# An encoder layer on eight cores: two turned blocks on TensorE instead of by DMA, loads of x on another queue, and weights in runs of 512 numbers

## The chip, the cores and the metric

The kernel runs on 8 cores of one Trainium2 chip. The batch of 16 sequences is split over the cores, two sequences each; the cores share nothing and don't speak to each other. The metric is the device time of the slowest core in microseconds (us).

## The reference

One layer over x (16 sequences of 2048 positions, 1024 channels), cut to what matters here:

```python
a = rmsnorm(h, g_mix); z = a @ w_in                  # q | k | v | zu | zv
attn_o = windowed_gqa(q, k, v, sink)                 # 8 heads, 128-blocks n-1, n, n+1
sgu_o  = chunked_sgu(zu, zv, ...)                    # 128x128 mixing of positions, 8 groups
merged = concat(rmsnorm(attn_o), rmsnorm(sgu_o))
h = h + merged @ w_out
gate, val = split(rmsnorm(h, g_ffn) @ w_up)          # 2 x 2816 columns
h = h + (gelu(dwconv3(gate)) * val) @ w_down
h = h + (p @ w_ple_proj) * sigmoid(rmsnorm(h, g_ple) @ w_ple_gate)
return rmsnorm(h, g_final)
```

## The kernel before

A core has 4096 rows: 32 blocks of 128 rows, or 16 pairs of 256. The work is written out as one list of jobs (`order()`: the lists `FIRST`, `STEADY`, `LAST`, then a loop over windows of 256 rows), and every engine goes through this one list in order and does its own part of each job. So an engine that waits in a job holds back all that it has later in the list.

The mixing part, for a block n: KV, Q (projections of a pair from xT, x turned on the host), SC, MASK, PV (attention), UVZ, LN_A, LN_B, MIX (gating of positions), NORM_ATT and NORM_SGU (ScalarE squares and sums, POOL scales the rows into `mrg`), T (a DMA transpose from SP's queue turns `mrg` into `mT`), OUT (TensorE multiplies `mT` by `wout`, VectorE adds the rows of x), STORE_H (SP stores the sum to `hmid` in DRAM), LOAD_X (SP loads the next rows of x into the ring of eight buffers). STATS and DIAG give the scales of the rows of x from the sums of squares.

Then the gated MLP by windows: LOAD_A loads rows of `hmid` into `hA`, NORM_A scales them, TURN turns them by DMA transpose into `cT`; the jobs U (w, ci), ci = 0 to 21, make 128 gate and 128 value columns each, with the conv taps on ScalarE and VectorE; U_END multiplies; DN is the product with `w_down`; NORM_P, TD, G, P3, SQ_OUT and FINAL are the embedding gate and the last norm. The first U jobs of window 0 stand among the last mixing jobs, in `LAST`:

```python
("NORM_A", 3), ("TURN", 2), ("TURN", 3), ("LOAD_DN", 0), ("LOAD_DN", 1), ("T", 30), ("OUT", 29), ("STORE_H", 29),
("MIX", 31), ("NORM_SGU", 31), ("LOAD_UP", 5, 0), ("LOAD_UP", 5, 1), ("U", 0, 0), ("OUT", 30), ("STORE_H", 30),
("T", 31), ("U", 0, 1), ..., ("U", 0, 3), ("U_END", 0, 2), ("OUT", 31), ...
```

In window 0, LOAD_R, LOAD_PT come ahead of U 0,10, NORM_A 4 and 5 ahead of U 0,14 and 0,18, LOAD_WG ahead of U 0,16, and SCALE_UP5 k (VectorE scales two slices of the last group of `w_up`, which U 0,19 to 0,21 use) behind U 0,10 + k.

All weights, xT and pT are float32 in DRAM and cast to bfloat16 by DMAs that POOL issues (the queue q0 of the profile, "software_dynamic"). `w_up` comes in six groups of two parts (gate, value), `w_down` in three pieces, each partition's part of a load lying in one run in DRAM. The plain loads and stores and the transposes leave from SP (q1, "hardware_dynamic"). `w_up` groups 0 to 4 are loaded in the mixing part, one part a pair of blocks, and scaled there by POOL (SCALE_UP).

Of the kernel before, what the change touches and what calls it, by code (L numbers as in the profile page):

```python
# [23 lines left out]
D = 1024  # L24
# [3 lines left out]
NBLK = NTOK // 128  # L28
# [46 lines left out]
TENSOR = ("KV", "RB", "Q", "SC", "PV", "UVZ", "MIX", "OUT", "U", "DN", "G", "P3")  # L75
# [110 lines left out]
def banks_of(jobs):  # L186

    at, turn = {}, 0
    for j in jobs:
        if j[0] in ("Q", "DN", "G") and j[2] == 1:  # L190
            at[j] = at[j[0], j[1], 0]
        elif j[0] in TENSOR:
            at[j] = 2 * (turn % 4)
            turn += 1
    return at
# [15 lines left out]
def build_nc():  # L211
    nc = bass.Bass("TRN2", target_bir_lowering=False, dynamic_dma_scratch_size=SCRATCH)

    def din(name, shape):
        return nc.dram_tensor(name, list(shape), F32, kind="ExternalInput").ap()

    x_d = din("x", [NTOK, D])
    xT_d = din("xT", [NPAIR, 128, 8 * PW])
# [5 lines left out]
    wup_d = din("w_up", [128, 16 * DFF])  # L224
    wdn_d = din("w_down", [128, NFC * D])
    wpg_d = din("w_pg", [128, 8 * D])
# [173 lines left out]
    with ExitStack() as st:  # L400
        def sem(name):
            return st.enter_context(nc.semaphore(name))


        x_in = [sem(f"x_in{k}") for k in range(8)]
        mT_in = [sem(f"mT_in{k}") for k in range(2)]
# [17 lines left out]
        k_made, v_made, rb_made, q_made, sc_made, pv_made, uvz_made, mix_made, out_made, gate_made, val_made, dn_made, g_made, p3_made = [  # L424
            sem(n) for n in ("k_made v_made rb_made q_made sc_made pv_made uvz_made mix_made out_made gate_made "
# [6 lines left out]
        va_ones, wkv_scaled, wq_scaled, wz_scaled, wout_scaled, up5_scaled, wg_scaled, bias_hi, bias_df, bias_lo, rb_copied, v_scaled, q_scaled, masked, den_done, rden_done, ao_done, ln_stats, ln_mv, ln_a, nn_done, sgo_done, h_added, halo_done, tap_left, tap_right, u_done, r_added, s_done, r_done, f_done = [  # L432
            sem(n) for n in ("va_ones wkv_scaled wq_scaled wz_scaled wout_scaled up5_scaled wg_scaled bias_hi bias_df bias_lo rb_copied v_scaled "
                             "q_scaled masked den_done rden_done ao_done ln_stats ln_mv ln_a nn_done sgo_done h_added halo_done "
# [3 lines left out]
            sem(n) for n in ("consts_set var_done rs_done rsh_done x_stats dg_done ln_rstd aos_done sgs_done up_scaled cb_done db_done o_rstd").split()]  # L438

# [9 lines left out]
        def tensor_program(pe):  # L449
# [9 lines left out]
            for job in jobs:  # L459
# [77 lines left out]
                elif name == "MIX":  # L537
# [72 lines left out]
        def scalar_program(act):  # L610
            q = Passed(act)

            def square_x(i):
                for bb in range(2):
                    n = 2 * i + bb
                    q.wait_ge(x_in[n % 8], 16 * (n // 8 + 1))
                    q.wait_ge(x_squared, n)
                    act.activation(junk, x_r[n % 8], AF.Square, accum_out=ss[:, 0, n:n + 1]).then_inc(x_squared)
# [95 lines left out]
        def vector_program(dve):  # L714
            q = Passed(dve)
            for job in jobs:
# [105 lines left out]
                elif name == "MIX":  # L822
# [74 lines left out]
        def gpsimd_program(pool):  # L897
# [45 lines left out]
            def load_xT(i):  # L943
                if i >= 4:
                    q.wait_ge(uvz_made, 2 * i - 6 if i < 6 else 2 * i - 2)
                pool.dma_start(xT_of(i), xT_d[i].rearrange("p (k t) -> p k t", k=8)).then_inc(xT_in[i if i < 4 else i % 2], 16)

            def rows(dram, k0, k1, n):
                return dram[:, k0 * n:k1 * n].rearrange("p (k n) -> p k n", n=n)

            for job in jobs:
                name = job[0]
                if name == "SETUP":
# [29 lines left out]
                elif name == "LOAD_UP":  # L983
                    gi, part = job[1], job[2]
                    c0, G = UPG[gi]
                    o = c0 * 2048 + part * G * 1024
# [4 lines left out]
                    pool.dma_start(up[gi, part], wup_d[:, o:o + G * 1024].rearrange("p (k n) -> p k n", k=8)).then_inc(up_in[gi, part], 16)  # L991
# [53 lines left out]
        def sync_program(sp):  # L1045
# [7 lines left out]
            for job in jobs:  # L1053
                name = job[0]
                if name == "SETUP":
# [17 lines left out]
                elif name == "T":  # L1073
# [69 lines left out]
def _host_layout(inp):  # L1143
# [11 lines left out]
    ups = []  # L1155
    for (c0, G) in UPG:
        for part in range(2):
            o = part * DFF + c0 * 128
            ups.append(kp(w_up[:, o:o + G * 128]))

    def pk(vec):
# [17 lines left out]
        "w_up": np.ascontiguousarray(np.concatenate(ups, axis=1)),  # L1179
        "w_down": kp(inp["w_down"][0]), "w_pg": kp(inp["w_ple_gate"][0]), "w_pp": kp(inp["w_ple_proj"][0]),  # L1180
# [25 lines left out]
```

## Time and profile before

| | |
|---|---|
| median of 3 runs | 1581.21 us (1579.33 to 1585.79) |
| the profiled execution | 1582.4 us, span 1580.9 us (core 2, the slowest) |
| spans of the eight cores | 1559.6, 1578.2, 1580.9, 1570.8, 1560.1, 1578.4, 1566.6, 1580.6 us |
| TensorE busy | 1460.5 us, 92% of the span |
| VectorE, ScalarE, POOL busy | 892.4, 709.7, 428.6 us |
| cast queue q0 | 8528 packets, 36.49 MB, 14.4% of 16 engines |
| plain queue q1 | 125472 packets, 110.40 MB, 26.3% of 16 engines |

All is from the slowest core unless another is named. Matmul ends are modelled, so a busy TensorE is not one at its peak. The share of a queue is the time that its packets took, over the time of all 16 DMA engines.

### The profile page before, as it was taken

How to read it: one execution, taken by the hardware profiler on the slowest of the kernel's cores; microseconds unless marked ns; L12 is line 12 of the kernel's file. 1: busy time of each engine (PE TensorE's matmuls, PEld its weight loads, DVE VectorE, ACT ScalarE, POOL GpSimd, SP SyncE). 2: the span in 40 equal slices, each digit the busy share in tenths (PEclk: the TensorE clock that was granted, in tenths of full speed). 3: DMA queues.
4: the chain of work that ended last, by engine and by line, in shares of the span. 5: the costliest groups of instructions: out<-in, count | busy, mean ns of one | idle time of the engine just before them, and what ended most of it. 6: DMA issues, size and time to landing. Idle time of an engine off the chain costs nothing.

```text
span 1580.9 us, 32445 instructions; the slowest of 8 cores (1559.6 to 1580.9 us)
## 1 busy us (share of the span) xinstructions
PE 1460.5 (92%) x10735; PEld 974.6 (62%) x10840; DVE 892.4 (56%) x1730; ACT 709.7 (45%) x1303; POOL 428.6 (27%) x804
## 2 busy tenths in 40 slices
PE   4688999999827899999999999999999999999996
PEld 3444555555415585766857667586775857768572
DVE  2675666666624474654746556474564745647464
ACT  3655666666712252443525335263342534425242
POOL 3344777777630111111102111021010111100101
PEclk9899999999968999999999999999999999999998
DMA  9846778776386902141322303223132131411022
GB/s 185 150 92 151 162 172 170 166 172 151 117 152 132 212 12 74 45 105 26 86 61 58 104 15 97 61 58 99 20 97 61 52 88 31 104 35 51 22 57 67
DMA packets 134165, 148.98 MB, mean 94 GB/s; under 512 B 105552, under 2 KB 107760, under 8 KB 131952
## 3 DMA queue, kind: packets, MB, share of 16 engines
q1 hardware_dynamic: 125472, 110.40, 26.3%
q0 software_dynamic: 8528, 36.49, 14.4%
q8 instruction: 90, 1.47, 0.4%
q14 instruction: 75, 0.61, 0.2%
HBM read 124.62 MB, written 33.55 MB: 100 GB/s over the span
## 4 chain that ended last, share of the span: by engine, by line
PE 64%; DMA 11%; issue 8%; DVE 7%; POOL 5%; ACT 4%; SPq 1%; DVEq 0%; POOLq 0%; ACTq 0%
PE ps L587 19%; PE ps L578 15%; PE ps L574 14%; PE ps L596 7%; DMA x<-x 4%; PE ps L535 3%; DMA mT<-mrg 3%; PE ps L557 3%; DMA wq<-w_q 1%; DVE t L854 1%; DVE hR L884 1%; DVE sg L881 1%; DMA hA<-hmid 1%; DMA hmid<-x 1%; ACT sg L707 1%
## 5 line engine op out<-in xcount | busy, mean ns | idle before, releaser
L574 PE MATMUL ps<-cT,upg 128*128 128x258 bf16 x2816 | 374.2, 274 | 4.9 <-DVE upv L740 3.1
L578 PE MATMUL ps<-cT,upv 128*128 128x256 bf16 x2816 | 364.9, 272 | 4.2 <-DVE uT L869 4.0
L587 PE MATMUL ps<-dn,uT 128*128 128x512 bf16 x1376 | 304.7, 379 | 1.7
L574 PEld LDWEIGHTS ps<-cT,upg 128*128 128x128 bf16 x2816 | 275.0, 98 | 48.9 <-issue 5.5
L685 ACT ACTIVATE t<-ps,convp 128x256 f32<-128x256 f32 x352 | 196.3, 562 | 240.7 <-PE ps L574 232.3
L578 PEld LDWEIGHTS ps<-cT,upv 128*128 128x128 bf16 x2816 | 272.8, 97 | 43.9 <-issue 8.2
L903 POOL TENSOR_SCALAR ss<-ss 128x1 f32<-128x1 f32 (+1 forms) x112 | 21.6, 193 | 935.0 <-ACT sg L711 396.0
L587 PEld LDWEIGHTS ps<-dn,uT 128*128 128x128 bf16 x1408 | 137.7, 98 | 162.8
L854 DVE SCALAR_TENSOR_TENSOR t<-ps,convp,t 128x256 f32<-128x256 f32 x352 | 169.6, 482 | 107.5 <-ACT t L685 107.1
L856 DVE SCALAR_TENSOR_TENSOR t<-ps,convp,t 128x256 f32<-128x256 f32 x352 | 170.3, 484 | 38.7 <-DVE t L854 2.3
L692 ACT ACTIVATE ge<-t 128x256 bf16<-128x256 f32 x352 | 144.0, 409 | 58.1 <-DVE t L856 55.0
L707 ACT ACTIVATE sg<-ps 128x1024 f32<-128x1024 f32 x32 | 32.8, 1024 | 280.4 <-PE ps L596 280.2
L557 PE MATMUL ps<-wout,mT 128*128 128x512 bf16 x495 | 118.0, 386 | 37.6 <-DMA mT<-mrg 34.8
L869 DVE TENSOR_TENSOR uT<-ge,ps 128x256 bf16<-128x256 bf16 x352 | 144.7, 411 | 6.7 <-ACT ge L692 6.5
L875 DVE TENSOR_TENSOR hR<-ps,hR 128x1024 f32<-128x1024 f32 x32 | 39.2, 1225 | 149.4 <-PE ps L587 149.4
L535 PE MATMUL ps<-wz,xT 128*128 128x512 bf16 x485 | 114.0, 380 | 4.1 <-ACT gvu L654 1.4
L596 PE MATMUL ps<-wg,dT 128*128 128x512 bf16 x496 | 114.9, 379 | 0.8
L557 PEld LDWEIGHTS ps<-wout,mT 128*128 128x128 bf16 x512 | 49.5, 99 | 98.4 <-issue 44.4
L647 ACT ACTIVATE E<-ps,rsx 128x1024 bf16<-128x1024 f32 x92 | 99.8, 1108 | 19.2 <-PE ps L510 16.3
L881 DVE SCALAR_TENSOR_TENSOR sg<-sg,ps 128x1024 f32<-128x1024 f32 x32 | 39.1, 1221 | 105.0 <-ACT sg L707 105.0
L786 DVE TENSOR_TENSOR E<-E,expb 128x1024 bf16<-128x1024 bf16 x92 | 66.3, 731 | 44.9 <-ACT E L647 44.1
L596 PEld LDWEIGHTS ps<-wg,dT 128*128 128x128 bf16 x512 | 50.1, 98 | 60.4
(108 smaller groups left out, 1448.4 us busy)
## 6 DMA issues: line engine op xcount, KB each, us to landing
x<-x SPq DMA_DIRECT2D x32, 512.0 KB, 4.5
hmid<-x SPq DMA_DIRECT2D x32, 512.0 KB, 4.2
hA<-hmid SPq DMA_DIRECT2D x32, 512.0 KB, 4.5
hR<-hmid SPq DMA_DIRECT2D x32, 512.0 KB, 4.7
out<-hR SPq DMA_DIRECT2D x32, 512.0 KB, 2.9
xT<-xT POOLq DMA_DIRECT2D x16, 512.0 KB, 7.9
upg<-w_up POOLq DMA_DIRECT2D x4, 1024.0 KB, 11.8
upv<-w_up POOLq DMA_DIRECT2D x4, 1024.0 KB, 11.5
```

The costliest lines, as they stand in the source:

```text
L535: mm = pe.matmul(ps(b + half), xT[:, k, ts], wz[half][:, k, :], start=k == 0, stop=k == 7)
L557: mm = pe.matmul(ps(b + half), mT_r[n % 2][:, k, :], wout[:, k, half * 512:half * 512 + 512], start=k == 0, stop=k == 7)
L574: mm = pe.matmul(ps(b)[:, 0:PW + 2], up[gi, 0][:, k, o:o + 128], cT[:, k, LH - 1:LH + PW + 1], start=k == 0, stop=k == 7)
L578: mm = pe.matmul(ps(b + 1)[:, 0:PW], up[gi, 1][:, k, o:o + 128], cT[:, k, LH:LH + PW], start=k == 0, stop=k == 7)
L587: mm = pe.matmul(ps(b), uT[:, ci, ts], dn_row(ci)[:, half * 512:half * 512 + 512], start=ci == 0, stop=ci == NFC - 1)
L596: mm = pe.matmul(ps(b), dT_of(n)[:, k, :], wg[:, k, half * 512:half * 512 + 512], start=k == 0, stop=k == 7)
L647: act.activation(E_r[(k - 1) % 4], ps(bank[job], 2), AF.Exp, scale=rsx_r[(kb // 2) % 4][:, 2 + kb % 2:3 + kb % 2]).then_inc(exp_done)
L685: act.activation(t1_r[c % 2], ps(bank[job])[:, 1:PW + 1], AF.Identity, scale=convp[:, ci, 1:2], bias=convp[:, ci, 3:4]).then_inc(tap_mid)
L692: act.activation(ge_r[c % 2], t1_r[c % 2], AF.Gelu_apprx_tanh).then_inc(ge_done)
L854: dve.scalar_tensor_tensor(t1, pg[:, 0:PW], convp[:, ci, 0:1], t1, ALU.mult, ALU.add).then_inc(tap_left)
L856: dve.scalar_tensor_tensor(t1, pg[:, 2:PW + 2], convp[:, ci, 2:3], t1, ALU.mult, ALU.add).then_inc(tap_right)
L869: dve.tensor_tensor(uT[:, ci, :], ge_r[c % 2], ps(bank["U", w, ci] + 1)[:, 0:PW], ALU.mult).then_inc(u_done)
```

## The change

Four edits. Weights and xT: `w_up`, `w_down`, `w_ple_gate` and xT are laid out on the host so that a run in DRAM has 512 numbers (384 for the two groups of three columns); a DMA packet then writes 1 KB (768 bytes). T for blocks 30 and 31 becomes eight TensorE transposes into a PSUM bank and a VectorE copy into `mT`. The rows of x for blocks 2 to 7 are loaded from POOL's queue, a pair behind each xT of the first four, and SP no longer waits for `wq` in its setup. LOAD_DN waits until the turned blocks 0 to 3 of `cT` have landed.

```diff
+BY_DMA = NBLK - 2
-TENSOR = ("KV", "RB", "Q", "SC", "PV", "UVZ", "MIX", "OUT", "U", "DN", "G", "P3")
+TENSOR = ("KV", "RB", "Q", "SC", "PV", "UVZ", "MIX", "T", "OUT", "U", "DN", "G", "P3")
...
-    xT_d = din("xT", [NPAIR, 128, 8 * PW])
+    xT_d = din("xT", [NPAIR, 4, 128, 2 * PW])
...
-    wup_d = din("w_up", [128, 16 * DFF])
-    wdn_d = din("w_down", [128, NFC * D])
-    wpg_d = din("w_pg", [128, 8 * D])
+    wup_d = {(gi, part): din(f"w_up{gi}{part}", [8, 128, G * 128]) for gi, (_, G) in enumerate(UPG) for part in range(2)}
+    wdn_d = din("w_down", [2 * NFC, 128, D // 2])
+    wpg_d = din("w_pg", [16, 128, D // 2])
...
+        def x_ready(w, n):
+            if 2 <= n < 8:
+                w.wait_ge(x_early[n // 2 - 1], 32)
+            else:
+                w.wait_ge(x_in[n % 8], 16 * (n // 8 + (n % 8 < 2)))
...
+                elif name == "T" and job[1] >= BY_DMA:          # TensorE
+                    n, b = job[1], bank[job]
+                    take(b, (m_copied, n - BY_DMA + 1))
+                    q.wait_ge(ident_in, 16)
+                    q.wait_ge(aos_done, n + 1)
+                    q.wait_ge(sgs_done, n + 1)
+                    for c in range(8):
+                        mm = pe.transpose(ps(b).bitcast(BF16)[:, c * 128:(c + 1) * 128], mrg_of(n)[:, c * 128:(c + 1) * 128], ident)
+                    mm.then_inc(t_made)
...
-                    q.wait_ge(mT_in[n % 2], 16 * (n // 2 + 1))
+                    if n < BY_DMA:
+                        q.wait_ge(mT_in[n % 2], 16 * (n // 2 + 1))
+                    else:
+                        q.wait_ge(m_copied, n - BY_DMA + 1)
...
+                elif name == "T" and job[1] >= BY_DMA:          # VectorE
+                    n = job[1]
+                    q.wait_ge(t_made, n - BY_DMA + 1)
+                    q.wait_ge(out_made, n - 1)
+                    dve.tensor_copy(mT_r[n % 2], ps(bank[job]).bitcast(BF16).rearrange("p (c t) -> p c t", c=8)).then_inc(m_copied)
...
-                pool.dma_start(xT_of(i), xT_d[i].rearrange("p (k t) -> p k t", k=8)).then_inc(...)
+                pool.dma_start(xT_of(i).rearrange("p (m k) t -> p m (k t)", m=4), xT_d[i].rearrange("m p c -> p m c")).then_inc(...)
...
                     for i in range(1, 4):
                         load_xT(i)
+                        for n in (2 * i, 2 * i + 1):
+                            pool.dma_start(x_r[n], x_d[n * 128:(n + 1) * 128, :]).then_inc(x_early[n // 2 - 1], 16)
...
-                    pool.dma_start(up[gi, part], wup_d[:, o:o + G * 1024].rearrange("p (k n) -> p k n", k=8)).then_inc(up_in[gi, part], 16)
+                    pool.dma_start(up[gi, part], wup_d[gi, part].rearrange("k p n -> p k n")).then_inc(up_in[gi, part], 16)
...
+                    for b in range(4):                          # LOAD_DN
+                        c_ready(q, b)
...
-                    load_x(2)
-                    load_x(3)
-                    q.wait_ge(wq_in[1], 16)
-                    for n in range(4, 8):
-                        load_x(n)
...
-                elif name == "T":                               # SP
+                elif name == "T" and job[1] < BY_DMA:
```

`w_down` and `w_ple_gate` are loaded as half rows of 512 numbers in the same way. The job lists are the same.

## Rows read from the trace of the kernel before

**Rows 1.** The page, TensorE: busy tenths in 40 equal slices.

```profile
PE   4688999999827899999999999999999999999996
```

**Rows 2.** By stage: busy us of each engine, TensorE clock, DMA share, GB/s.

```profile
150.00:440.00 290.00, 275.21 (x2231) 158.48 (x2273) 191.14 (x326) 189.62 (x268) 210.04 (x388) 0.99 0.70 156
...
470.00:483.00 13.00, 0.15 (x1) 0.14 (x2) 0.00 (x0) 0.00 (x0) 0.00 (x0) 0.50 1.01 207
...
500.00:520.00 20.00, 20.00 (x183) 17.60 (x181) 14.18 (x38) 8.42 (x19) 0.00 (x0) 1.00 0.95 206
...
560.00:1581.00 1021.00, 1002.23 (x7149) 700.10 (x7192) 578.58 (x1146) 420.67 (x869) 141.12 (x253) 1.00 0.24 61
```

**Rows 3.** The chain of waits, 420 to 560 us: start, us, what.

```profile
448.76 33.84 DMA mT<-mrg
...
499.78 19.48 DMA hA<-hmid
```

**Rows 4.** TensorE in order of time, 432 to 565 us: start, us, what.

```profile
446.46 1.06 PE L574 MATMUL ps<-cT,upg 128*128 128x258 bf16 x8 [1.85 <-DVE cT L847]
...
494.54 3.40 PE L557 MATMUL ps<-wout,mT 128*128 128x512 bf16 x15 [1.34 <-DVE t L856]
497.77 1.06 PE L574 MATMUL ps<-cT,upg 128*128 128x258 bf16 x8
...
499.54 1.06 PE L574 MATMUL ps<-cT,upg 128*128 128x258 bf16 x8
...
535.98 18.94 PE L587 MATMUL ps<-dn,uT 128*128 128x512 bf16 x86
```

**Rows 5.** POOL in order of time, 425 to 545 us.

```profile
444.30 0.69 POOL L912 TENSOR_SCALAR mrg<-sgo,sst 128x512 bf16<-128x512 f32 x1 [0.17 <-POOL sst L909]
...
447.20 1.17 POOL L1000 DMA_DIRECT2D dn<-w_down  x2
448.90 0.19 POOL L903 TENSOR_SCALAR sst<-sst 128x1 f32<-128x1 f32 x1 [0.52 <-ACT mrg L666]
...
449.97 0.69 POOL L912 TENSOR_SCALAR mrg<-sgo,sst 128x512 bf16<-128x512 f32 x1 [0.18 <-POOL sst L909]
451.31 0.60 POOL L991 DMA_DIRECT2D upg<-w_up  x1 [0.65 <-POOL mrg L912]
```

**Rows 6.** Instructions on the tile x, 120 to 440 us: duration min/median/max in ns.

```profile
L832 DVE TENSOR_TENSOR x<-ps,x x26: 1210/1221/1225, 121.6 to 420.7; 128x1024 f32<-128x1024 f32 x26
```

**Rows 7.** DMA issues of the whole span: count, median us to landing.

```profile
cT<-cb SPq DMA_TRANSPOSE x32, 3.8
```

**Rows 8.** DMA queues and issues, 440 to 500 us.

```profile
q0 software_dynamic: 576, 5.24, 50.0%
...
upv<-w_up POOLq DMA_DIRECT2D x1, 768.0 KB, 29.2
```

**Rows 9.** ScalarE in order of time, 0 to 130 us.

```profile
45.15 1.06 ACT L618 ACTIVATE junk<-x 128x1024 bf16<-128x1024 f32 x1 [6.47 <-DMA x<-x]
```

**Rows 10.** The chain of waits, 0 to 160 us.

```profile
133.08 11.71 DMA x<-x
```

**Rows 11.** By stage, 97 us to the first U: core 0, core 2.

```profile
sum 335.00, PE 326.11 PEld 183.14 DVE 223.63 ACT 211.30 POOL 236.11; mean PE 46.59 PEld 26.16 DVE 31.95 ACT 30.19 POOL 33.73
...
sum 349.00, PE 326.42 PEld 184.58 DVE 225.22 ACT 211.95 POOL 239.39; mean PE 46.63 PEld 26.37 DVE 32.17 ACT 30.28 POOL 34.20
```

**Rows 12.** The cast queue from 563 to 569 us, one pT load.

```profile
q0 software_dynamic: 144, 0.13, 23.3%
```

**Rows 13.** POOL in order of time, 0 to 60 us.

```profile
8.31 0.62 POOL L968 DMA_DIRECT2D wsT<-wsT  x1
8.83 0.69 POOL L970 DMA_DIRECT2D ind<-ind  x1
...
27.51 0.60 POOL L939 TENSOR_SCALAR dg<-ident,rsx 128x128 bf16<-128x128 bf16 x1 [14.35 <-DMA ident<-ident]
```

**Rows 14.** The cast queue in the mixing part, 150 to 440 us.

```profile
q0 software_dynamic: 2736, 14.16, 29.5%
```

More of the change, by code:

```diff
@@ L191, in banks_of @@
             at[j] = at[j[0], j[1], 0]
-        elif j[0] in TENSOR:
+        elif j[0] in TENSOR and not (j[0] == "T" and j[1] < BY_DMA):
             at[j] = 2 * (turn % 4)
@@ L405, in build_nc @@
         x_in = [sem(f"x_in{k}") for k in range(8)]
+        x_early = [sem(f"x_early{k}") for k in range(3)]
         mT_in = [sem(f"mT_in{k}") for k in range(2)]
@@ L615, in square_x @@
                     n = 2 * i + bb
-                    q.wait_ge(x_in[n % 8], 16 * (n // 8 + 1))
+                    x_ready(q, n)
                     q.wait_ge(x_squared, n)
@@ L945, in load_xT, with half_rows @@
                     q.wait_ge(uvz_made, 2 * i - 6 if i < 6 else 2 * i - 2)
-                pool.dma_start(xT_of(i), xT_d[i].rearrange("p (k t) -> p k t", k=8)).then_inc(xT_in[i if i < 4 else i % 2], 16)
+                pool.dma_start(xT_of(i).rearrange("p (m k) t -> p m (k t)", m=4), xT_d[i].rearrange("m p c -> p m c")).then_inc(xT_in[i if i < 4 else i % 2], 16)
             def rows(dram, k0, k1, n):
                 return dram[:, k0 * n:k1 * n].rearrange("p (k n) -> p k n", n=n)
+            def half_rows(t):
+                return t.rearrange("p k (h n) -> p (k h) n", h=2)
             for job in jobs:
@@ L999, in gpsimd_program @@
                     q.wait_ge(*((out_made, NBLK) if job[1] == 2 else (uvz_made, NBLK)))
-                    pool.dma_start(dn_a if job[1] == 0 else dn_b[:, c0 - DNA:c1 - DNA, :], rows(wdn_d, c0, c1, D)).then_inc(dn_in[job[1]], 16)
+                    for b in range(4):
+                        c_ready(q, b)
+                    pool.dma_start(half_rows(dn_a if job[1] == 0 else dn_b[:, c0 - DNA:c1 - DNA, :]), wdn_d[2 * c0:2 * c1].rearrange("k p n -> p k n")).then_inc(dn_in[job[1]], 16)
                 elif name == "LOAD_WG":
                     q.wait_ge(out_made, NBLK)
-                    pool.dma_start(wg, rows(wpg_d, 0, 8, D)).then_inc(wg_in, 16)
+                    pool.dma_start(half_rows(wg), wpg_d.rearrange("k p n -> p k n")).then_inc(wg_in, 16)
                     pool.dma_start(wp, rows(wpp_d, 0, 2, D)).then_inc(wp_in, 16)
@@ L1154, in _host_layout, with halves @@
     w_up = np.asarray(inp["w_up"][0], f)
-    ups = []
-    for (c0, G) in UPG:
+    ups = {}
+    for gi, (c0, G) in enumerate(UPG):
         for part in range(2):
             o = part * DFF + c0 * 128
-            ups.append(kp(w_up[:, o:o + G * 128]))
+            ups[f"w_up{gi}{part}"] = np.ascontiguousarray(w_up[:, o:o + G * 128].reshape(8, 128, G * 128))
+    def halves(w):
+        w = np.asarray(w, f)
+        return np.ascontiguousarray(w.reshape(-1, 128, 2, D // 2).transpose(0, 2, 1, 3).reshape(-1, 128, D // 2))
     def pk(vec):
@@ L1178, in _host_layout @@
         "w_out": kp(inp["w_out"][0]),
-        "w_up": np.ascontiguousarray(np.concatenate(ups, axis=1)),
-        "w_down": kp(inp["w_down"][0]), "w_pg": kp(inp["w_ple_gate"][0]), "w_pp": kp(inp["w_ple_proj"][0]),
+        **ups,
+        "w_down": halves(inp["w_down"][0]), "w_pg": halves(inp["w_ple_gate"][0]), "w_pp": kp(inp["w_ple_proj"][0]),
         "gvec": gvec, "convp": convp, "bs8": bs8, "ind16": ind16, "wsT": wsT, "dtab": dtab,
@@ L1200 @@
         m["x"] = np.ascontiguousarray(xc.reshape(NTOK, D))
-        m["xT"] = np.ascontiguousarray(xc.reshape(NPAIR, PW, 8, 128).transpose(0, 3, 2, 1).reshape(NPAIR, 128, 8 * PW))
+        m["xT"] = np.ascontiguousarray(xc.reshape(NPAIR, PW, 4, 2, 128).transpose(0, 2, 4, 3, 1).reshape(NPAIR, 4, 128, 2 * PW))
         m["pT"] = np.ascontiguousarray(p[2 * c:2 * c + 2].reshape(NPAIR, PW, 2, 128).transpose(0, 3, 2, 1).reshape(NPAIR, 128, 2 * PW))
```

12 lines of the change are left out of this document (5 added, 7 removed).

## The prediction

> **What bounds the kernel now.** I read the page first, then the busy time by stage, then the chain of waits over the one bad stage, then each engine there in order of time. The page's row of TensorE shows a slow start (three slices), a mixing part near full, one hole in slices 12 and 13, and then full slices to the end [rows 1]. By stage [rows 2]: from 560 us on TensorE is busy 1002 of 1021 us, and nothing of the change but weights already loaded reaches in there; in the mixing part it is busy 275 of 290 us; at 470 to 483 us it does 0.15 us of work while the DMA engines are full. So the last 1045 us stay (first DN product at 535.98 [rows 4] to the end of the span at 1580.9), and the question is how much earlier that first DN product starts.
>
> The chain names the hole [rows 3]: the DMA transpose of block 30's merged rows (T 30) is issued at 448.76 and lands 33.84 us later; OUT 30 and with it TensorE stand. The cause is on POOL [rows 5]: two `w_down` loads leave at 447.20 and the last `w_up` group from 451.31. In that stretch the cast queue moves 5.24 MB in only 576 packets [rows 8], so a packet is a whole partition's row of the load, and the transpose's small packets take turns with them. A second, smaller wait of the kind follows in the chain: block 4's `hA` takes 19.48 us [rows 3].
>
> **The change, part by part.**
>
> *T 30 and T 31 on TensorE.* Removed: two DMA transposes. Added on TensorE: eight 128x128 transposes each. Eight products twice as wide take 1.06 us [rows 4]; I take 0.6 us, between nothing and that. Added on VectorE: two copies of 128x1024 out of PSUM, bounded by the 1.22 us of the add of that size [rows 6]; the copy of 30 lies behind OUT 29 on TensorE, that of 31 behind the next U jobs. T 30 stands ahead of OUT 29 in the order, so TensorE now blocks there until POOL has scaled block 30's rows, at 444.30 + 0.69 = 444.99 [rows 5]. From there I lay the list end to end: T 30 0.6, OUT 29 3.45, MIX 31 0.5, U 0,0 1.77, OUT 30 3.45, T 31 0.6, three U jobs 5.3, OUT 31 3.45 (U: 497.77 to 499.54; OUT: 3.40 at 494.54 [rows 4]). U 0,4 then starts at 464.1, where it started at 497.77: 33.7 us earlier, if nothing else is late.
>
> *LOAD_DN waits for the turned blocks 0 to 3.* The last of them leaves SP's queue just ahead of T 30 at 448.76 [rows 3] and lands some 3.8 us later [rows 7], so POOL issues `w_down` at about 452.5 instead of 447.20. Behind it on POOL stands NORM_SGU 31, which took from 448.90 to 450.66 [rows 5]: now until about 452.5 + 1.2 + 1.8 = 455.5. T 31 waits for it, but TensorE comes to T 31 only at 445.0 + 9.8 = 454.8, so this costs 0.7 us at most. If POOL's issues take longer, it is paid in full.
>
> *What is late next.* SCALE_UP5 sits in VectorE's order at U 0,10, and needs the last `w_up` group. U 0,10 would come at 464.1 + 6 x 1.77 = 474.7. But the group's first half ends a queue of 4.46 MB (3.67 of them `w_down`) that now starts 5 us later, while the stores of blocks 29 to 31, `hA` 4 and 5, the final gain and one `hR` (7 x 0.52 = 3.67 MB) come earlier and share the engines. Full engines move 206 to 207 GB/s [rows 2], so 8.13 MB take 39.5 us: 492. Some of the seven come later; I take 490. Bounds: no sharing, 4.46/0.207 = 21.5 us, 474, no wait; or the rate of before, 5.24 MB from 451.31 until the second half landed 29.2 us later [rows 5, 8], 0.18 MB per us: 45 us, 498. From there twelve U jobs are left, 21.2 us, so DN 0 starts at 490 + 21.2 = 511.2 instead of 535.98: **25 us** gained, bounds 17 (by 498) and 40 (no wait: 464.1 + 18 x 1.77 = 496). The last part of `w_down` must be there 3 us into DN 0: 7.47 MB cast and 4.2 MB plain, 11.7/0.206 = 57 us after 452.5, 509: in time. The `hA` wait goes: an `hA` of eight 4 KB packets an engine now waits for eight short turns, not eight long ones.
>
> *1 KB packets in the mixing part.* Here the plain stores and loads of x share the engines with the `w_up` and xT loads: the chain shows a load of block 11 of 11.71 us at 133.08 [rows 10]. What such waits cost in all is read from another core: core 0 comes through the same work in 335 us and core 2 in 349, with 326 us of TensorE work in both [rows 11]. So 14 us at most on the slowest cores, nothing at least. I take **10**, nearer the upper row, since the long load of the chain ran beside a cast load.
>
> *The start.* x 2 to 7 move from SP's queue in between xT 1, 2, 3 on POOL's, and SP's wait for `wq` goes. ScalarE stood 6.47 us for block 5, until 45.15 [rows 9], so it was free at 38.68. In the new order 3.2 MB cast and 2.1 MB plain end with block 5, with 1.75 MB on SP's queue beside them: 7.0/0.207 = 34 us, from 2 us on, 36: in time. Blocks 2 and 3 come at 28 by the same count. Six more issues of 0.6 us stand on POOL ahead of its first statistics; there POOL waited 14.35 us for `ident` [rows 13], which hides them. I take **5**, bounds -3 (blocks 2 and 3 late) and 8.
>
> *The issue of more packets on POOL.* An xT load becomes 512 packets instead of 128, a `w_up` load of four columns 1024. The two nearest rows are a load of 128 rows at 0.62 us and one of 16 rows at 0.69 [rows 13]: eight times the packets, the same issue. I take nothing. The other end is an issue that grows as the packets: 4 x and 8 x 0.6, +1.8 and +4.2 us.
>
> Sum: 25 + 10 + 5 = 40. The profiled execution took 1582.4 (span 1580.9), 1.2 above the median of the runs; 1542.4 less 1.2 gives **1541**. By the bounds, 40 + 14 + 8 = 62 gives 1519, and 17 + 0 - 3 = 14 gives 1567.
>
> **The rivals.**
>
> *Small packets cost more a byte.* In the mixing part the cast queue takes 0.295 x 290 x 16 us for 14.16 MB, 97 ns per 1000 bytes [rows 14]. The one load that already has 1 KB packets, pT, takes 0.233 x 6 x 16 / 144 = 155 ns a packet in one stretch [rows 12]: 1.6 times as much. Against it: it is only eight packets an engine, much of it start-up. With 1.6 the last `w_down` lands at (7.47 x 1.6 + 4.2)/0.206 = 78 us after 452.5, 531, so DN 0 at 528 (8 gained); xT at the start takes 6 us more (-1); the mixing part fills the engines to 0.70 [rows 2] + 0.18 and gains nothing: 1574.
> The Trainium skill's Perfetto Trace Analysis, section DMA Optimizations, speaks for this rival and so against the change: larger DMAs use HBM better, and those under 2 KB carry a significant overhead each. The Trainium skill's DMA: Bandwidth & Descriptors, section Why small descriptors are slow (HBM only), gives about 3 cycles a packet beside one for each 32 bytes, an estimate of 9% at 1 KB, by which 4.46 MB would take 2 us more and the sum come to 1543; this trace has no long train of 1 KB packets that decides between the two.
>
> *POOL's issue grows with the packets (slower).* Over ten pairs of blocks that is 10 x (1.8 + 4.2) = 60 us on a POOL busy 210 of 290 us [rows 2]. If all of it counts, the mixing part is 60 longer instead of 10 shorter; at the end NORM_SGU 31 also waits for 28 x 0.6 us of `w_down` issues, which the wait for `w_up` hides. 1581 + 60 - 25 - 3 = 1613. It turns the sign once POOL adds over 30 us, 3 us a pair. The equal issues of 16 and 128 rows speak against it.
>
> *The packets don't help the plain queue.* If the two queues share as before, the mixing part keeps its 10 and `hA` holds TensorE again, up to the 6 us by which the eighteen U jobs after 497.77 took longer than 18 x 1.77: 1551 to 1557. T 30 no longer hangs on it, so most is kept.
>
> *The hole moves whole.* `w_up` lands at 498 or later, and mixing and start give nothing: 1564 to 1570.
>
> **How the numbers follow.** Forecast 0.60; packets don't help 0.14; hole moves 0.10; dearer bytes 0.06; POOL 0.10. Without the last two the cases lie from 1519 to 1570; their ends are thin, so 1520 to 1569 for 8 in 10. A measurement of this kernel can't tell less than about 0.5% (1573 to 1589) from no change: faster 0.85 (the first three and a little of the fourth), same 0.06, slower 0.09.
>
> **What would show it.** No wait of OUT 30 on a DMA; U 0,4 some 20 to 45 us earlier; a new wait of VectorE for the last `w_up` group before U 0,10, with TensorE standing 10 to 15 us; no x load over 8 us in the mixing part; core spans closer together; POOL's `w_up` issues still under 1 us. I would be wrong if POOL's busy time and issues fill the mixing part, if cast loads land well after 12 us, or if DN 0 doesn't start before 520.

## The result and the profile after

The median went from 1581.46 to 1566.43 us; the ratio is 0.9879, 95% interval 0.9845 to 0.9913. Two of the five runs of the changed kernel and one of the kernel before were disturbed and count in the medians but not in the ratio; the other three of the changed kernel took 1561.7, 1563.2 and 1566.4. The kernel is faster by 15 us by the medians and by 19 by the ratio. The time lies in the range on record, near its upper end, but the gain that was forecast was 40. The profiled execution took 1561.7 (span 1560.2, core 6). The cores' spans, 1559.6 to 1580.9 before, are now 1549.0 to 1560.2: mean 1571.9 before, 1555.7 after.

Four marks cut each core's execution into the terms of the prediction: the first OUT product (end of the start), the last UVZ product (end of the mixing part), the first DN product (end of the transition), and the end.

| us | start, to first OUT | mixing, to last UVZ | transition, to first DN | first DN to the end |
|---|---|---|---|---|
| before, core 2 (slowest) | 97.1 | 334.8 | 104.1 | 1044.9 |
| after, core 6 (slowest) | 98.9 | 332.3 | 84.0 | 1045.0 |
| gained on the slowest core | -1.8 | 2.5 | 20.1 | 0 |
| forecast | 5 | 10 | 25 | 0 |
| gained on the mean of 8 cores | -0.8 | 1.8 | 15.3 | 0 |

The page of the changed kernel, the row of TensorE in 40 slices, answers to [rows 1]. The hole in slices 12 and 13, at 2 and 7 tenths before, is at 8 and 6 now, and the first slice is emptier (3 for 4).

```profile
PE   3789999999986999999999999999999999999996
```

By stage on core 6 (busy us of PE, PEld, DVE, ACT, POOL; granted clock; DMA share; GB/s), answering to [rows 2]:

```profile
150.00:440.00 290.00, 272.48 (x2226) 156.61 (x2268) 193.13 (x327) 188.97 (x268) 215.12 (x388) 0.99 0.77 159
...
483.00:498.00 15.00, 0.10 (x1) 0.00 (x0) 1.58 (x5) 0.01 (x1) 2.35 (x3) 0.67 1.04 165
...
515.00:1560.00 1045.00, 1026.39 (x7282) 713.47 (x7328) 586.21 (x1159) 422.84 (x875) 143.36 (x257) 1.00 0.26 65
```

A hole of 15 us stands at 483 to 498, with the DMA engines full, as the 13 us of [rows 2] were. The chain of waits now names another load there, and the long `x` loads of the mixing part on it are 7 to 8 us (11.71 in [rows 10]):

```profile
209.35 7.48 DMA x<-x
...
235.79 7.83 DMA x<-x
...
284.31 7.88 DMA x<-x
...
465.14 31.07 DMA upg<-w_up
```

TensorE in order of time, answering to [rows 4]: the transposes of blocks 30 and 31, U 0,4, the stop in U 0,14, and DN 0.

```profile
442.53 1.01 PE L567 MATMUL ps<-ident,mrg 128*128 128x128 bf16 x8 [5.92 <-POOL mrg L939]
...
454.42 0.61 PE L567 MATMUL ps<-ident,mrg 128*128 128x128 bf16 x8
...
464.33 1.06 PE L596 MATMUL ps<-cT,upg 128*128 128x258 bf16 x8
...
498.32 1.86 PE L600 MATMUL ps<-cT,upv 128*128 128x256 bf16 x8 [15.22 <-DVE uT L896]
...
515.24 5.13 PE L609 MATMUL ps<-dn,uT 128*128 128x512 bf16 x23
```

U 0,4 starts at 464.33 (464.1 forecast, 497.77 before). TensorE then works on without a stop to 483, and stops because VectorE, which frees the PSUM banks, stands in its own order at the scaling of the last `w_up` group, ahead of U 0,10's end:

```profile
496.31 0.55 DVE L762 TENSOR_SCALAR upg<-upg,gvec 128x384 bf16<-128x384 bf16 x2 [17.94 <-DMA upg<-w_up]
```

All DMA of core 6 from the issue of `w_down` to that point, 448 to 496.5 us, answering to [rows 8]:

```profile
DMA packets 6264, 9.04 MB, mean 186 GB/s; under 512 B 176, under 2 KB 5237, under 8 KB 6261
...
q0 software_dynamic: 5109, 4.80, 75.3%
q1 hardware_dynamic: 1152, 4.19, 24.6%
```

POOL in order of time, answering to [rows 5], shows what nobody had counted: it stands 11.49, 25.57, 3.99 and 9.90 us at DMA issues, with no semaphore to wait for ("issue").

```profile
448.43 2.29 POOL L1032 DMA_DIRECT2D dn<-w_down  x2 [3.78 <-DMA cT<-cb]
...
465.14 0.95 POOL L1021 DMA_DIRECT2D upg<-w_up  x1 [11.49 <-issue]
491.66 0.88 POOL L1021 DMA_DIRECT2D upv<-w_up  x1 [25.57 <-issue]
496.53 1.15 POOL L1032 DMA_DIRECT2D dn<-w_down  x1 [3.99 <-issue]
...
513.58 1.22 POOL L1035 DMA_DIRECT2D wg<-w_pg  x1 [9.90 <-issue]
```

The start on core 6: ScalarE's square of block 2 waits 18.83 us for its load, and POOL's statistics and TensorE's row broadcast (L493) behind it wait in turn.

```profile
36.54 1.06 ACT L640 ACTIVATE junk<-x 128x1024 bf16<-128x1024 f32 x1 [18.83 <-DMA x<-x]
...
43.05 0.58 PE L493 MATMUL ps<-dg,ones 128*128 128x256 bf16 x2 [5.94 <-POOL dg L967]
```

### The profile page after: what moved, and what is told of

It reads as the page before. It is cut to its first block, busy times and chain, and to the rows that moved or that the text cites. A ratio compares the mean times of both kernels' runs of the same rounds, so it can differ in the third digit from the quotient of the medians.

```text
span 1560.2 us, 32475 instructions; the slowest of 8 cores (1549.0 to 1560.2 us)
## 1 busy us (share of the span) xinstructions
PE 1461.2 (94%) x10751; PEld 974.7 (62%) x10856; DVE 895.6 (57%) x1732; ACT 709.7 (45%) x1303; POOL 441.7 (28%) x810
## 4 chain that ended last, share of the span: by engine, by line
PE 67%; issue 8%; DMA 7%; DVE 6%; POOL 6%; ACT 4%; SPq 0%; DVEq 0%; POOLq 0%; ACTq 0%
PE ps L609 19%; PE ps L600 15%; PE ps L596 15%; PE ps L618 7%; PE ps L545 3%; DMA x<-x 3%; PE ps L579 3%; DMA upg<-w_up 2%; PE ps L505 1%; DVE hR L911 1%; DVE sg L908 1%; DVE t L881 1%; ACT sg L729 1%; DMA hmid<-x 1%; POOL sst L936 1%
## 5 line engine op out<-in xcount | busy, mean ns | idle before, releaser
L729 ACT ACTIVATE sg<-ps 128x1024 f32<-128x1024 f32 x32 | 32.8, 1024 | 280.7 <-PE ps L618 280.5
L545 PEld LDWEIGHTS ps<-wz,xT 128*128 128x128 bf16 x512 | 49.2, 99 | 62.6 <-issue 9.7
## 6 DMA issues: line engine op xcount, KB each, us to landing
upv<-w_up POOLq DMA_DIRECT2D x4, 1024.0 KB, 12.1
```

The source lines that it names most:

```text
L545: mm = pe.matmul(ps(b + half), xT[:, k, ts], wz[half][:, k, :], start=k == 0, stop=k == 7)
```

## The experiments

Ratios are to the kernel before on the same chip, whose median was 1581.5 us beside `after` and 1588.3 to 1589.2 us beside the others, so kernels are compared by their ratios. Two kernels whose intervals overlap are called not told apart. The marks are means over the eight cores of one profiled execution, in us. The diffs show the main lines of each edit.

| kernel | median us | ratio, 95% interval | first SC | first OUT | mixing | transition | first DN |
|---|---|---|---|---|---|---|---|
| before | 1581.5 | 1 | 34.5 | 96.4 | 331.2 | 99.3 | 526.9 |
| after | 1566.4 | 0.9879 (0.9845, 0.9913) | 41.6 | 97.2 | 329.4 | 84.0 | 510.6 |
| old_layout | 1563.7 | 0.9854 (0.9820, 0.9887) | 41.0 | 96.8 | 330.3 | 80.4 | 507.5 |
| layout_only | 1566.1 | 0.9846 (0.9803, 0.9889) | 34.2 | 92.3 | 330.3 | 90.7 | 513.3 |
| x_on_sp | 1555.8 | 0.9799 (0.9766, 0.9833) | 33.9 | 89.8 | 330.0 | 83.4 | 503.2 |
| up_first | 1567.2 | 0.9874 (0.9846, 0.9902) | 42.5 | 98.0 | 329.1 | 69.6 | 496.7 |
| xT_only | 1560.0 | 0.9831 (0.9796, 0.9867) | 34.4 | 91.1 | 330.4 | 80.8 | 502.3 |
| runs_1024 | 1560.6 | 0.9828 (0.9794, 0.9863) | 41.7 | 97.6 | 327.8 | 83.0 | 508.4 |
| no_turn_wait | 1562.6 | 0.9845 (0.9813, 0.9878) | 43.1 | 99.0 | 329.5 | 81.1 | 509.6 |
| half_read | 1558.1, one run | | 41.4 | 97.2 | 327.1 | 83.9 | 508.2 |
| x23_on_sp | 1563.4 | 0.9833 (0.9812, 0.9853) | 41.4 | 96.5 | 330.6 | 83.8 | 510.9 |
| x23_held | 1564.0 | 0.9849 (0.9829, 0.9870) | 34.6 | 95.8 | 329.1 | 84.5 | 509.4 |
| sp_held | 1564.1 | 0.9845 (0.9829, 0.9862) | 39.0 | 96.1 | 330.1 | 83.5 | 509.7 |
| plain_late | 1563.1 | 0.9833 (0.9811, 0.9854) | 42.8 | 98.5 | 329.9 | 77.3 | 505.7 |
| x_sp_1024 | 1557.3 | 0.9809 (0.9780, 0.9839) | 34.0 | 91.0 | 327.1 | 82.9 | 501.0 |
| all_three | 1552.7 | 0.9781 (0.9759, 0.9803) | 34.3 | 91.8 | 326.9 | 77.1 | 495.8 |

### Which part gives what

**old_layout**: the changed kernel with w_up, w_down, w_pg and xT laid out as before.

```diff
-    xT_d = din("xT", [NPAIR, 4, 128, 2 * PW])
+    xT_d = din("xT", [NPAIR, 128, 8 * PW])
...
-    wdn_d = din("w_down", [2 * NFC, 128, D // 2])
+    wdn_d = din("w_down", [128, NFC * D])
```

> The changed kernel with the layout in DRAM undone (one run a partition again), all else kept. If 1 KB packets help the plain loads and the start (the forecast's terms), this is 10 to 15 us slower than the changed kernel, about 1575, with x loads of 7 to 12 us in the mixing part. If the packets do nothing for the plain queue (theory P: the two queues share bytes, not turns), this is within 3 us of the changed kernel, about 1563. If the many packets do harm because POOL stands at its issues (theory Q), this is faster than the changed kernel by 3 us or more, POOL's last w_up issue comes within 2 us of NORM_SGU 31, and the first DN product starts before 510.

**layout_only**: the kernel before with the new layout alone (the same lines the other way, in the kernel before).

> The kernel before with the new layout in DRAM and nothing else. By the forecast's reasoning T 30 and hA are no longer starved: T 30's transpose lands in about 15 us instead of 34 and the time falls by 20 to 30 us, to about 1555. By theory P (shares by bytes) T 30 still waits some 25 to 34 us and the time is within 5 us of the kernel before. By theory Q it is slower than before, since POOL also stands in the setup and between the w_down and w_up issues.

Each half gives about all of the gain by itself, 1.5%. The layout costs the transition 3.6 us where the turned blocks are on TensorE (80.4 to 84.0), and wins 8.6 where they still go by DMA (99.3 to 90.7). The chain of waits of layout_only says why it wins: T 30 takes 15.40 us where it took 33.84 [rows 3]. T 31, which took 4.2 us before, is now the one that waits, so less than half of these 18 us is left as a gain.

```profile
447.46 15.40 DMA mT<-mrg
...
471.10 12.53 DMA mT<-mrg
```

Why it costs 3.6 us beside the turned blocks on TensorE, the chain of old_layout shows. There the hole is held by block 4's `hA` instead of by `w_up`:

```profile
475.13 29.60 DMA hA<-hmid
```

With whole rows a packet, 1.6 MB of plain transfers go before the first half of the last `w_up` group has landed, and `hA` is late; with 1 KB packets 4.2 MB go before it (`hA` 11.0 us), and `w_up` is late. The packets choose who waits.

So the two edits cure one hole, and don't add. A likely reason, which no run shows by itself, is that the transposes take turns with the casting queue by packets: more and shorter packets (14661 for 2736 in the mixing part, below) would be shorter turns. The Trainium skill's DMA: Bandwidth & Descriptors, section Queues, rings and completion order, has each DMA engine go round its queues packet by packet; these 33.84 and 15.40 us agree with it in their direction, while the `x` loads of the mixing part, at 4.3 to 4.5 us in the median with either layout, show nothing of it.

**x_on_sp**: the changed kernel with x 2 to 7 issued by SP as before, with its wait for `wq`.

```diff
-                        for n in (2 * i, 2 * i + 1):
-                            pool.dma_start(x_r[n], x_d[n * 128:(n + 1) * 128, :]).then_inc(x_early[n // 2 - 1], 16)
...
+                    load_x(2)
+                    load_x(3)
+                    q.wait_ge(wq_in[1], 16)
+                    for n in range(4, 8):
+                        load_x(n)
```

> The changed kernel with x 2 to 7 loaded from SP's queue as before, with SP's wait for wq back. If the move of these loads is what cost the start (first attention scores at 43.6 us against 34.9), they come back to about 35 and the first OUT product to 92 to 95, 3 to 7 us earlier than in the changed kernel, and the whole is 3 to 7 us faster. If it is the 1 KB packets of xT that let the plain loads go ahead of them, the first KV product stays at 20 to 23 us and the whole gains 2 us at most.

The first OUT comes 7.4 us earlier than in the changed kernel and the ratio falls by 0.8 points: the move of x, forecast as a gain, is a loss. Against before, which loads x the same way, x_on_sp is 6.6 us ahead at that mark, although its first KV product starts later (20.1 against 16.7 us).

**up_first**: the last `w_up` group queued ahead of the second piece of `w_down`.

```diff
-        ("NORM_A", 3), ("TURN", 2), ("TURN", 3), ("LOAD_DN", 0), ("LOAD_DN", 1), ("T", 30), ...
+        ("NORM_A", 3), ("TURN", 2), ("TURN", 3), ("LOAD_DN", 0), ("T", 30), ...
...
-        ... ("LOAD_UP", 5, 0), ("LOAD_UP", 5, 1), ("U", 0, 0), ...
+        ... ("LOAD_UP", 5, 0), ("LOAD_UP", 5, 1), ("LOAD_DN", 1), ("U", 0, 0), ...
```

> The changed kernel with the last w_up group queued ahead of the second piece of w_down. If the wait of VectorE for that group (15 us of TensorE) is a matter of the order of the loads alone, U 0,10 is not held up, the first DN product starts at about 500 and the whole is some 15 us faster, about 1548. If the bytes between the end of the mixing part and the first DN products set the end (12 MB at 207 GB/s, about 57 us after the first w_down issue), the wait moves to the DN products themselves, which stand for the second or third piece of w_down, and the whole gains 0 to 6 us.

DN 0 starts 13.9 us earlier, and the whole takes as long: DN stops inside for `w_down` (16.0 us on the mean of the cores), as the waits of TensorE on the slowest core show (total, times, longest). The loads are bound as one train; their order only picks who waits.

```profile
PE ps L609 <- DMA dn<-w_down: 13.5, 1, 13.5
```

### Packets, bytes and the wait for the turned blocks

**xT_only**: x_on_sp with the weights laid out as before; only xT keeps runs of 512.

```diff
-    wdn_d = din("w_down", [2 * NFC, 128, D // 2])
+    wdn_d = din("w_down", [128, NFC * D])
```

> x 2 to 7 on SP's queue as before, T 30 and 31 on TensorE and LOAD_DN's wait kept, and only xT laid in runs of 512; w_up, w_down and w_ple_gate again one run a partition. If the start's gain (first OUT product at 89.8 us on average instead of 96.4) comes from xT's packets alone, it stays. If the weights' small packets and the full queue of POOL cost the end of the mixing part some 4 us, the stretch from the last UVZ to the first DN product falls from 83.4 to about 80 us on average and the whole comes to about 1552; if they cost nothing, it is the same as with all weights in runs of 512, about 1556. By the forecast's reasoning (weights' packets help x in the mixing part) it is 10 us slower than that.

The first OUT stays at 91.1: the start's gain of x_on_sp is xT's packets. They let SP's loads of x come sooner: up to the first OUT ScalarE stands 10.6 us for x on the mean in x_on_sp and 12.1 in xT_only, for 22.2 before. What the weights' packets add is not resolved by the ratios (0.9831 and 0.9799).

**runs_1024**: the changed kernel with runs of 1024 numbers, 2 KB packets.

```diff
-    xT_d = din("xT", [NPAIR, 4, 128, 2 * PW])
+    xT_d = din("xT", [NPAIR, 2, 128, 4 * PW])
...
-    wdn_d = din("w_down", [2 * NFC, 128, D // 2])
+    wdn_d = din("w_down", [NFC, 128, D])
```

> The changed kernel with runs of 1024 numbers (768 for the groups of three columns), so half the packets, 2 KB each. If POOL stands at its issues because a bounded number of packets can be outstanding, the waits of 8 us in the setup and 11 and 25 us ahead of the last w_up issues vanish or fall below 5 us. If these waits cost time, the first DN product comes 3 us or more earlier than 510.6 on average; if only the bytes count, it stays within 3 us. The first KV product moves from 20.9 us about half the way back to 16.8.

POOL no longer stands at its issues:

```profile
451.13 2.00 POOL L1032 DMA_DIRECT2D dn<-w_down  x2 [3.81 <-DMA cT<-cb]
456.38 0.83 POOL L1021 DMA_DIRECT2D upg<-w_up  x1 [0.69 <-POOL mrg L939]
457.21 0.75 POOL L1021 DMA_DIRECT2D upv<-w_up  x1
```

Yet the transition is only 1.0 us shorter. The `w_up` group is issued earlier and lands as late, 45.1 us behind the issue of `w_down` on the mean of the cores, for 46.3: the standing POOL is a sign of the long train, and costs little by itself. The casting queue over the mixing part, 150 to 420 us (packets, MB, share of 16 engines), first before, then after, then runs_1024, each on its slowest core, shows what a packet's size costs:

```profile
q0 software_dynamic: 2736, 14.16, 31.7%
```

```profile
q0 software_dynamic: 14661, 14.17, 36.2%
```

```profile
q0 software_dynamic: 7472, 14.16, 30.7%
```

The share differs from core to core (28.3 to 31.7% before, 35.2 to 39.3% after). On the mean of the eight cores it is 30.0, 37.2 and 31.3%: the same bytes take 24% more engine time in packets of 1 KB, and 4% more in packets of 2 KB. The Trainium skill's DMA: Bandwidth & Descriptors, section Why small descriptors are slow (HBM only), has a fixed cost of about 3 cycles a packet, by which the estimate in the prediction was 9% at 1 KB; the 24% measured are over twice that, and what else lies in the time of a packet isn't shown here.

**no_turn_wait**: LOAD_DN without its wait for the turned blocks 0 to 3.

```diff
-                    for b in range(4):
-                        c_ready(q, b)
```

> The changed kernel without LOAD_DN's wait for the turned blocks. w_down leaves some 4 us earlier. If the bytes set the first DN product, it comes up to 4 us earlier and the whole is 2 to 4 us faster. If the transposes of blocks 2 and 3 are starved by w_down even in 1 KB packets, U 0,0 starts 4 to 12 us later and the gain is eaten or more.

The transition is 2.9 us shorter on the mean (3.8 is what POOL waits there), first DN 1.0 earlier, and the ratio isn't told apart from the changed kernel's.

**half_read**: `w_up` groups 0 to 4 are read as 2-byte zeros, half the bytes in DRAM; their products are left out of the result.

```diff
-pool.dma_start(up[gi, part], wup_d[gi, part].rearrange("k p n -> p k n"))
+pool.dma_start(up[gi, part], (wup_d[gi, part].bitcast(BF16) if gi < 5 else wup_d[gi, part]).rearrange("k p n -> p k n"))
```

> The changed kernel with groups 0 to 4 of w_up read as 2-byte zeros, so these loads read half as many bytes from DRAM in the same number of 1 KB packets and without a cast; the products with these groups are left out by this. If the plain loads of the mixing part share bytes of DRAM with the cast loads (theory P), the stretch from the first OUT to the last UVZ falls from 329 us on average to 326 or less and the spread over the cores shrinks. If they take turns by packets, or are late for reasons of their own queue, it stays at 328 to 331.

The mixing part falls by 2.3 us only, to 327.1, between the two forecasts, so this run decides for neither. What loads of x cost there can be read directly: how long ScalarE stands for them from 97 to 427 us, in us, on cores 0 to 7; at the right the mixing part's mean and its slowest core.

```
before       1.3 11.5 11.8  5.6  1.1 10.7  5.0 14.4   mean 7.7   331.2  337.2
old_layout   2.5  6.2 13.6  8.3  1.6  6.6  3.3  7.7   mean 6.2   330.3  340.3
xT_only      4.8  0.8 11.0  6.0  2.8  8.4  6.7 13.6   mean 6.8   330.4  342.6
after        6.9  3.0  9.6  5.9  6.7  1.2  6.8  3.8   mean 5.5   329.4  333.6
layout_only  8.2 11.8 10.9  1.2 13.2  0.9  2.9  6.5   mean 7.0   330.3  336.0
x_on_sp      6.4  8.7  5.5 11.6 11.0  7.2  7.5  3.0   mean 7.6   330.0  334.6
runs_1024    1.6  8.8  1.5  6.2  1.3  5.0  5.9  0.6   mean 3.9   327.8  332.9
half_read    1.3  4.8  0    4.2  0    2.6  7.0  0.7   mean 2.6   327.1  330.7
```

All these waits together are 5.5 to 7.7 us on the mean in the kernels without 2 KB packets and with all of `w_up` read. With `w_up` in packets of 1 KB (after, layout_only, x_on_sp) neither the waits nor the mean mixing part differ from those with a whole partition's row a packet (before, old_layout, xT_only); only the slowest core of the one profiled execution is 1 to 9 us shorter. Packets of 2 KB take 2 to 4 us of waits off, and 2 us of the mean; with x_sp_1024 and all_three that makes three kernels at 327 to 328.

### The start

**x23_on_sp**: x 2 and 3 back on SP, x 4 to 7 still on POOL.

```diff
-                        for n in (2 * i, 2 * i + 1):
+                        for n in (2 * i, 2 * i + 1) if i > 1 else ():
...
+                    load_x(2)
+                    load_x(3)
```

> After, with x 2 and 3 again SyncE's (right behind the sink values) and only x 4 to 7 on POOL, behind xT 2 and xT 3. After has its first OUT at 97 us on the mean of the cores, and the kernel with all six loads back on SyncE had it at 90; x 2 and 3 landed at 36 us in after, late for ScalarE's squares and POOL's statistics of pair 1. Theory A (the loss at the start is x 2 and 3 alone, which stand behind xT 1 in the queue of casting loads): first SC at 34 to 35 us, first OUT at 88 to 91, the whole 6 to 9 us below after. Rival B (all six x loads cost there, by what they take from xT and wq and by POOL's time at their issues): first OUT at 94 to 97 and the whole within 3 us of after. Rival C (six loads on SyncE's queue in the first 20 us hold back the casting loads, so four fewer than in the kernel before is better than all six): first OUT under 88.

Theory A fell, and rival B's numbers came (96.5 us, 3 us below after): x 2 and 3 are there (squares at 18 to 22 us on core 4), and the first score still comes at 41.4. POOL now stands for `ident`, which lands 28.9 us after its issue (20.6 in x_on_sp), since SP without its wait sends the broadcast loads of `lng` and `lnb` beside x 2 and 3 and the casting loads wait:

```profile
34.56 0.73 POOL L966 TENSOR_SCALAR dg<-ident,rsx 128x128 bf16<-128x128 bf16 x1 [18.77 <-DMA ident<-ident]
```

**x23_held**: the same with SP's wait for `wq` behind x 3; **sp_held**: the changed kernel with that wait alone.

```diff
+                    q.wait_ge(wq_in[1], 16)
                     sp.dma_start(bsf[0:8, :], bs8_d)
```

> After, with x 2 and 3 on SyncE and, behind them, SyncE's wait for w_q that the change removed along with the x loads (it now holds the broadcast loads of the norms' weights, 0.5 MB, and the small constants); x 4 to 7 stay on POOL. Theory A (two things cost in after: x 2 and 3 late behind the casting loads, and the broadcast loads that now run ahead of w_q and ident): w_q and ident land at 21 to 26 us, first SC at 34 to 35 us on the mean of the cores, first OUT at 89 to 92, the whole 5 to 8 us below the kernel with x 2 and 3 back but no wait (1563.4). Rival B (x 4 to 7 on POOL's queue cost the time, by their place ahead of xT 3 and w_z): first SC may come at 34 to 37, but first OUT stays at 95 to 98 and the whole within 3 us of it.

> After, with SyncE's wait for w_q put back alone, ahead of the broadcast loads; x 2 to 7 stay on POOL. Theory A: ident and w_q land 2 to 4 us earlier than in after, but ScalarE's squares still stand until x 2 lands (34 to 36 us), so first SC comes at 40 to 41 us and the whole is 0 to 3 us below after (1563 to 1566). Rival B (the broadcast loads were the whole loss of the start): first SC at 34 to 36 us, the whole 6 to 9 us below after.

x23_held brings the first score to 34.6 and loses it again 8 us later, at the next pair, as ScalarE and TensorE of core 2 show:

```profile
43.12 1.06 ACT L640 ACTIVATE junk<-x 128x1024 bf16<-128x1024 f32 x1 [5.92 <-DMA x<-x]
...
46.65 0.61 PE L520 MATMUL ps<-qT,kz 64*128 64x512 bf16 x2 [6.03 <-ACT E L669]
```

The square of block 4 stands in ScalarE's order ahead of the exponentials. So rival B is shown, with x 4 to 7 on POOL costing 6.0 us at the first OUT (95.8 for 89.8 in x_on_sp): each x pair that stands behind casting loads holds ScalarE when its turn comes. sp_held gives 2.6 us at the first score and 1.1 at the first OUT: the wait that went was a small part of the loss.

### The bytes of the transition, and a faster version

**plain_late**: SP holds the final gain and the first two `hR` until the last `w_up` group has landed.

```diff
                     q.wait_ge(h_stored[6], 16 * (NBLK // 8))
+                    q.wait_ge(up_in[5, 1], 16)
                     sp.dma_start(gfin_bc, gfin_d.partition_broadcast(128)).then_inc(gfin_in, 16)
```

> After, with one added wait: SyncE holds the load of the last norm's weights and the h blocks of the first two residual sums (3 times 0.52 MB, issued at 468 us in after, needed long after DN 0) until the second half of w_up's last group has landed. Theory A (the transition is bound by bytes: 5.25 MB of casting loads and 4.7 MB of plain ones in 48 us, 207 GB/s): 1.57 MB less ahead of w_up is 7.6 us at that rate, so w_up's last group lands 5 to 8 us earlier, VectorE's wait of some 14 us in front of U 0, 10 falls to 6 to 9, DN 0 begins at 503 to 506 us on the mean of the cores (510.6 in after), the whole 5 to 7 us below after. Rival B (the casting queue has its own pace and the plain loads take nothing from it): DN 0 within 1.5 us of after and the whole the same. Rival C (what is held back is late for its own use, or meets the next loads of w_down): DN 0 earlier, but the time from DN 0 to the end, 1045 us, grows by as much.

The transition falls by 6.7 us; VectorE's wait on the slowest core is 10.6 where it was 17.9. So 1.57 MB of plain loads ahead of `w_up` cost about what bytes cost at the engines' rate (7.6 us). But rival C came too: what was held back now runs beside the last part of `w_down`, DN waits 2.2 us for it on the mean, and the time from DN 0 to the end is 1047.2 us for 1045.1. On the mean of the cores the whole is 2.8 us shorter, and the ratio isn't told apart from the changed kernel's.

```profile
DVE upg L762 <- DMA upg<-w_up: 10.6, 1, 10.6
```

**x_sp_1024**: x_on_sp with the weights in runs of 1024; **all_three**: that and the held loads.

```diff
-    wdn_d = din("w_down", [2 * NFC, 128, D // 2])
+    wdn_d = din("w_down", [NFC, 128, D])
```

> After with x 2 to 7 back on SyncE, and w_up, w_down and w_pg in runs of 1024 numbers (2 KB packets); xT stays in runs of 512. With x on SyncE alone the whole was 1555.8 us, DN 0 at 503.2; with runs of 1024 for everything alone 1560.6, DN 0 at 508.4 against 510.6, and POOL no longer stood at its DMA issues. Theory A (POOL's standing and the smaller packets cost 2 to 3 us of the transition, beside the start): DN 0 at 500 to 501.5, the whole 1552 to 1554. Rival B (what runs of 1024 gave lay in xT's packets at the start, KV 17.4 against 20.9): DN 0 at 503 and the whole 1555 to 1557.

> The kernel with x 2 to 7 on SyncE and weights in runs of 1024, and with SyncE's three loads held until w_up's last group has landed. If the start and the bytes of the transition are separate terms, DN 0 is at 495 to 498 us and the whole 1546 to 1550. If the bytes are not what bounds the transition, it is the same as the kernel without the held loads, within 3 us.

x_sp_1024 has DN 0 2.2 us earlier than x_on_sp, but its time isn't told apart from it. all_three has the lowest median and ratio here: 1552.7 us, 0.9781 (0.9759 to 0.9803), whose interval lies wholly below that of the changed kernel; from x_on_sp and x_sp_1024 it isn't told apart. The first DN comes at 495.8 as forecast, but from there to the end it takes 1049.0 us, for 1044.7 in x_sp_1024; 2.5 us of it are DN's waits for `w_down`. So of the 5.2 us that the held loads win up to DN 0, 4.3 are lost again behind it. The slowest core of the profiled execution is 9 us behind the mean at DN 0 besides (504.5).

## Why the prediction was too high

**Right: the transition's mechanism and order.** OUT 30 waits for no DMA, U 0,4 starts at 464.33 (464.1), U 0,10 begins at 474.95 (474.7), VectorE's order then stands for the last `w_up` group and TensorE stands 15.2 us (10 to 15), DN 0 starts at 515.2 (before 520). That the times agree to 0.3 us is partly luck: they were counted on the clock of the kernel before, without the 15 us that mixing and start were to win, and these two won 0.7 together. Counted from the last UVZ product, U 0,4 comes after 33.1 us (32.2). The `hA` wait went as forecast (11.0 us for 19.48; 29.60 in old_layout). The time after DN 0 didn't move.

**Mis-sized: when `w_up` lands, 25 us became 20.1.** The prediction let 8.13 MB go at 207 GB/s from 452.5, with 490 chosen between 474 and 498. `w_down` was issued at 448.43, 4 us earlier than forecast, and `w_up` was there at 496.3: 47.9 us against 37.5, longer than the upper bound's 45. In that time 9.04 MB went, at 186 GB/s. 0.9 MB of it the step had not counted (eight plain transfers instead of seven, and some of the second half of `w_up`), 4 us. And the step let the full rate begin with the issue: in the first 6.6 us only 0.4 MB went, which loses 4 to 5 us; from 455 us on it was 209 GB/s, the rate of the forecast. 490 had also been taken 2 us below the sum's own 492. plain_late shows the bytes as the limit (6.7 us off the transition for 1.57 MB). "Small packets cost more a byte", the rival at 1.6 times, came to 1.24 times the engine time in the mixing part, but it doesn't show in this train: runs_1024, in packets of 2 KB, has the same 209 GB/s from 454 to 496.3 us.

**Failed: the mixing part, 10 us became 2.5.** The step took the difference of core 0 and core 2, 335 and 349 us [rows 11], as what a slow core could win. The difference was indeed mostly waits for x (1.3 and 11.8 us), but 1 KB packets did not remove them; they left the mean where it was and at best spread them more evenly (core 0 now 6.9, core 2 9.6). The step's own sign, no x load over 8 us, held on the chain of core 6 but not on every core (a load on core 3 took 10.4 us), and it was a poor sign of a gain: the median landing of an x load, 4.3 us on the mean of the cores, is the same before and after.

**Failed: the start, +5 us became -1.8.** The count had block 5 in by 36 us and blocks 2 and 3 by 28; block 2's square began at 36.54. The bytes were added as if they moved at 207 GB/s from 2 us on, with the casting queue keeping pace beside SP's loads. Core 6 moved 5.89 MB from 2 to 36.5 us, 171 GB/s, and the casting loads come behind the plain ones (last section). Two effects lie in the term: the move of x lost 7.4 us (x_on_sp against after), xT's packets won 4 to 7 (layout_only, xT_only and x_on_sp against before). The bound of -3 held for the sum because the two nearly cancel.

**Half right: POOL's issues.** They grew a little, as the lower end had it: two `w_down` loads 2.29 us (1.17), a `w_up` load 0.95 (0.60). That POOL would stand at an issue for 4 to 26 us while earlier casting loads were outstanding was not in the prediction. On this path it cost little: runs_1024 is without it, with a transition 1.0 us shorter.

**The rivals.** "The hole moves whole" (1564 to 1570, with 0.10) came nearest: `w_up` at 496 for its 498, and nothing from mixing and start together. "The packets don't help the plain queue" holds for the x loads of the mixing part, and not for `hA` or for x at the start; the transposes were helped most (15.40 for 33.84 us), and those of blocks 30 and 31 the changed kernel no longer made by DMA.

Left open: why POOL stands at issues behind the 3584 KB of `w_down` in 1 KB packets, and not in 2 KB packets, half as many. No run changed anything else there.

## What to carry to other kernels

Before two cures are added up, ask whether they cure the same hole: here each half of the change alone gave all of the gain. A difference between cores that is made of waits for a shared resource is not a prize for the slowest core; price it by the mean over the cores. Where a stage is bound by bytes, reordering loads moves the wait to another consumer. Holding back bytes that nobody needs yet helps only as far as nothing is late for it afterwards (SP's three loads: 6.7 us off the transition, 2.8 off the whole on the mean of the cores).

## What the runs showed of the hardware

- Casting loads of 14.2 MB took 24% more DMA engine time in 1 KB packets than in packets of a whole partition's row, and 4% more in 2 KB packets (37.2, 30.0 and 31.3% of 16 engines over 270 us, mean of eight cores). With the engines full, 1 KB and 2 KB packets moved the same 209 GB/s (after from 455 us, runs_1024 from 454 us).
- POOL stood at DMA issues for 4 to 26 us behind `w_down` in 1 KB packets; with packets of 2 KB (runs_1024), or the old layout (old_layout), it didn't.
- A DMA transpose and a plain load waited less beside casting loads in small packets: T 30 15.40 us for 33.84 (layout_only, before), `hA` 11.0 us for 29.60 (after, old_layout).
- Casting loads in 1 KB packets give way to plain ones: the first KV product, which needs the first xT, started at 20.1 us with x 2 and 3 loaded beside it (x_on_sp) and at 17.5 with SP held back (sp_held); in whole-row packets, with x 2 and 3 beside it, at 16.7 (before).
